# A hybrid decoder layer on one core: output product split by features, router product taken from h

### What does this kernel compute?

```python
r = head_norm(r, ret_g) * silu(rg)          # 4 heads of 64
d = head_norm(d, gdn_g) * silu(dz)          # 4 heads of 128
c = head_norm(c, hg_g) * silu(hgt)          # 4 heads of 64
mixed = concatenate([r, d, c], axis=-1)     # 1024 features
h = x + mixed @ w_out
hn = h * rsqrt(mean(h * h) + EPS) * ffn_gain
pg = softmax(hn @ w_rg)                     # 4 groups
el = hn @ w_re                              # 32 experts; top 2 of the chosen group
h = h + moe(hn)
out = rms_norm(h, final_gain)
```

### Which lines change?

Four things, all in the mixer.

- The features of the two side branches (retention and HGRN2, blocks 0, 1, 6, 7 of the concatenation) are gated, normed, transposed and multiplied with w_out on their own, ahead of those of the gated delta rule (blocks 2 to 5); both halves sum in the same accumulators. `sides` picks the two outer quarters. ScalarE squares the sides by itself (`rh_sq`).
- TensorE's tail is written anew around that, with the filler cut into other pieces.
- The router's product takes the transposes of h itself, not of the normed row; the root is applied when the logits are copied (`scale=r2`), which now wait for `hn_ready`. On VectorE the root over h and `hnb` come behind the two gain copies.
- The two loads of w_out stand behind units (1,1) and (1,2).

```diff
@@ -151,6 +151,11 @@
     return ap.unsqueeze(ap.ndim).to_broadcast(list(ap.shape) + [n])
 
 
+def sides(ap, n):
+
+    return ap.rearrange("p (a b) -> p a b", b=n)[:, ::3, :]
+
+
 def heads(ap, n):
 
     return ap.unsqueeze(1).to_broadcast([ap.shape[0], n, ap.shape[1]])
@@ -320,7 +325,7 @@
 
         PER = {"unit_used": 2 * NG, "proj_copied": NG, "xnT": 2, "xg": 2, "qk_sq": 2, "x_loaded": 16, "xres_loaded": 16, "rot_loaded": 16,
                "hn_stored": 32, "UT": LEVELS, "Z": LEVELS - 1, "Zs": LEVELS - 1, "dU": LEVELS - 1,
-               "tU": LEVELS - 1, "tconv": 3, "qktok": 2, "cb_in": 3, "taps": 3, "cy": 3, "cexp": 3, "cs": 3, "hKQ": 4, "tm": 2,
+               "tU": LEVELS - 1, "tconv": 3, "qktok": 2, "cb_in": 3, "taps": 3, "cy": 3, "cexp": 3, "cs": 3, "hKQ": 4, "tm": 2, "mT": 2,
                "t2": 2, "hA": 4, "hatt": 4, "T": LEVELS - 1}
 
         def at(name, i, k=None):
@@ -355,7 +360,7 @@
 
             return t * (2 * NG // 4) + (2 * n + half) // 4
 
-        DVE_LINKS, ACT_LINKS = 67, 2
+        DVE_LINKS, ACT_LINKS = 79, 2
         block = ctx.enter_context(nc.Block())
 
 
@@ -399,8 +404,8 @@
                     sp.dma_start(x_all[:, t, :], x_view[t]).then_inc(sem("x_all_loaded1"), 16)
             for n in range(NG):
                 load_w(1, n)
-                if n in (5, 6):
-                    load_w_out((n - 5) * KD // 2)
+                if n in (1, 2):
+                    load_w_out((n - 1) * KD // 2)
             with sp.Fori(2, NT) as t:
                 for n in range(NG):
                     load_w(t, n)
@@ -678,26 +683,35 @@
                 each_head(0, qkm, vn, "o2")
                 E.wait("keys", i)
                 each_head(3, kdec, vn, "dS")
+                E.wait("sides_mixed", i)
+                transposes(1, cols(obuf, 0, 2) + cols(obuf, 6, 2), "tm")
                 group(7, 5, 8)
-                group(8, 0, 5)
+                group(8, 0, 1)
+
+                def out_products(blocks, first):
+                    for n in range(2):
+                        for j, k in enumerate(blocks):
+                            last = t_.matmul(ps[4 + n][:, :], mT[:, k, :], wout[:, k, n * 512:(n + 1) * 512],
+                                             start=first and j == 0, stop=not first and j == 3)
+                    return last
+
+                pe.wait_ge(sem("w_out_loaded"), 32)
+                E.wait("od", i)
+                E.wait("mT", i, 1)
+                out_products((0, 1, 6, 7), True)
+                group(8, 1, 5)
 
                 E.wait("mixed", i)
-                transposes(1, cols(obuf, 0, 4), "tm")
-                transposes(2, cols(obuf, 4, 4), "tm")
+                transposes(2, cols(obuf, 2, 4), "tm")
                 group(8, 5, 8)
-                pe.wait_ge(sem("w_out_loaded"), 32)
                 E.wait("mT", i)
-                for n in range(2):
-                    for k in range(KD):
-                        last = t_.matmul(ps[4 + n][:, :], mT[:, k, :], wout[:, k, n * 512:(n + 1) * 512],
-                                         start=k == 0, stop=k == KD - 1)
-                last.then_inc(sem("wo"), 1)
-                group(9, 0, 7)
-
-                E.wait("hn_ready", i)
-                transposes(0, cols(hnb, 0, 4), "t2")
-                transposes(3, cols(hnb, 4, 4), "t2")
-                group(9, 7, 8)
+                out_products((2, 3, 4, 5), False).then_inc(sem("wo"), 1)
+                group(9, 0, 4)
+
+                E.wait("h_ready", i)
+                transposes(0, cols(hbuf[:, :], 0, 4), "t2")
+                transposes(3, cols(hbuf[:, :], 4, 4), "t2")
+                group(9, 4, 8)
                 E.wait("h2T", i)
                 for k in range(KD):
                     last = t_.matmul(ps[5][:, 32:68], mT[:, k, :], wr[:, k, :], start=k == 0, stop=k == KD - 1)
@@ -939,6 +953,8 @@
 
                 E.wait("hOU", i)
                 s.activation(obuf[:, 768:1024], ps[1][:, 0:256], ACT.Copy, scale=0.5).then_inc(sem("h_out"), 1)
+                E.wait("h_out", i)
+                s.activation(sides(hQ[:, 0:1024], 256), sides(obuf, 256), ACT.Square).then_inc(sem("rh_sq"), 1)
                 group(6)
                 E.wait("vnew", i)
                 s.activation(vn, b4(4), ACT.Copy).then_inc(sem("vn"), 1)
@@ -947,7 +963,7 @@
                     last = s.activation(S[:, h, :], S[:, h, :], ACT.Copy, scale=eGL[:, h:h + 1])
                 last.then_inc(sem("Sdec"), 1)
                 E.wait("od", i)
-                s.activation(hQ[:, 0:1024], obuf, ACT.Square).then_inc(sem("o_sq"), 1)
+                s.activation(hQ[:, 256:768], obuf[:, 256:768], ACT.Square).then_inc(sem("o_sq"), 1)
                 group(7)
                 group(8)
                 if nxt:
@@ -959,7 +975,8 @@
                 s.activation(hnb, hbuf[:, :], ACT.Square, accum_out=ss2).then_inc(sem("h_sq"), 1)
                 group(9)
                 E.wait("rt", i)
-                s.activation(lg[:, i, :], ps[5][:, 32:68], ACT.Copy).then_inc(sem("logits"), 1)
+                E.wait("hn_ready", i)
+                s.activation(lg[:, i, :], ps[5][:, 32:68], ACT.Copy, scale=r2).then_inc(sem("logits"), 1)
 
 
             act.wait_ge(sem("x_all_loaded0"), 16)
@@ -1291,33 +1308,40 @@
                 link(tt(three(he[:, 0:256], 2, P), three(ps[2][:, 0:256], 2, P), heads(cn("pair"), 2), ALU.mult))
                 link(tt(ShB, ShB, three(he[:, 0:256], 2, P), ALU.add))
 
+                E.wait("r_out", i)
+                E.wait("rh_sq", i)
+                gs = sides(gt, 256)
+                link(tt(gs, sides(obuf, 256), gs, ALU.mult))
+                hs = hQ[:, 0:1024].rearrange("p (a h c) -> p a h c", a=4, h=4)[:, ::3, :, :]
+                link(v.reduce_sum(sh[:, 0:8].rearrange("p (a h) -> p a h", a=2), hs, AX.X))
+                link(v.tensor_scalar(mh[:, 0:8], sh[:, 0:8], 1.0 / 64, EPS, ALU.mult, ALU.add))
+                rsqrt(mh[:, 0:8], rh[:, 0:8], th_[:, 0:8])
+                tt(obuf.rearrange("p (a h c) -> p a h c", a=4, h=4)[:, ::3, :, :],
+                   gt.rearrange("p (a h c) -> p a h c", a=4, h=4)[:, ::3, :, :],
+                   bc(rh[:, 0:8].rearrange("p (a h) -> p a h", a=2), 64), ALU.mult).then_inc(sem("sides_mixed"), 1)
+
                 od = three(obuf[:, 256:768], 4, P)
                 E.wait("o1", i)
                 link(tt(od, b4(5), bc(eG, P), ALU.mult))
                 E.wait("o2", i)
                 link(tt(od, od, b4(0), ALU.add))
-                E.wait("r_out", i)
-                E.wait("h_out", i)
                 tt(od, od, bc(sg4, P), ALU.mult).then_inc(sem("od"), 1)
                 E.wait("od", i)
-                tt(gt, obuf, gt, ALU.mult)
+                link(tt(gt[:, 256:768], obuf[:, 256:768], gt[:, 256:768], ALU.mult))
+                E.wait("tm", i, 1)
+                tt(mT.rearrange("p (a b) n -> p a b n", a=4)[:, ::3, :, :], ps[1].rearrange("p (a b n) -> p a b n", a=2, b=2),
+                   bc(sides(gmc, 2), P), ALU.mult).then_inc(sem("mT"), 1)
 
                 E.wait("o_sq", i)
-                link(v.reduce_sum(sh, hQ[:, 0:1024].rearrange("p (a b) -> p a b", a=16), AX.X))
-                link(v.reduce_sum(th_[:, 0:4], sh[:, 4:12].rearrange("p (a b) -> p a b", a=4), AX.X))
-                link(v.tensor_scalar(mh, sh, 1.0 / 64, EPS, ALU.mult, ALU.add))
-                link(v.tensor_scalar(mh[:, 4:12].rearrange("p (a b) -> p a b", a=4), bc(th_[:, 0:4], 2), 1.0 / P,
-                                     EPS, ALU.mult, ALU.add))
-                rsqrt(mh, rh, th_)
-                tt(obuf.rearrange("p (a b) -> p a b", a=16), gt.rearrange("p (a b) -> p a b", a=16), bc(rh, 64),
-                   ALU.mult).then_inc(sem("mixed"), 1)
+                link(v.reduce_sum(sh[:, 8:12], three(hQ[:, 256:768], 4, P), AX.X))
+                link(v.tensor_scalar(mh[:, 8:12], sh[:, 8:12], 1.0 / P, EPS, ALU.mult, ALU.add))
+                rsqrt(mh[:, 8:12], rh[:, 8:12], th_[:, 8:12])
+                tt(od, three(gt[:, 256:768], 4, P), bc(rh[:, 8:12], P), ALU.mult).then_inc(sem("mixed"), 1)
                 E.wait("dS", i)
                 E.wait("Sdec", i)
                 link(tt(S, S, b4(3), ALU.add))
-                E.wait("tm", i, 1)
-                tt(mT[:, 0:4, :], b4(1), bc(gmc[:, 0:4], P), ALU.mult)
                 E.wait("tm", i)
-                tt(mT[:, 4:8, :], b4(2), bc(gmc[:, 4:8], P), ALU.mult).then_inc(sem("mT"), 1)
+                tt(mT[:, 2:6, :], b4(2), bc(gmc[:, 2:6], P), ALU.mult).then_inc(sem("mT"), 1)
                 if not nxt:
 
                     pick(0, NT - 1)
@@ -1327,14 +1351,14 @@
                 E.wait("wo", i)
                 tt(hbuf[:, 0:512], hbuf[:, 0:512], ps[4][:, :], ALU.add)
                 tt(hbuf[:, 512:1024], hbuf[:, 512:1024], ps[5][:, :], ALU.add).then_inc(sem("h_ready"), 1)
+                E.wait("t2", i, 1)
+                tt(mT[:, 0:4, :], b4(0), bc(g2c[:, 0:4], P), ALU.mult)
+                E.wait("t2", i)
```

(5 more changed lines are left out.)

### What does the profiler show before the change?

The page is one execution under the profiler, slowest core; times in us unless marked ns, Lnnn a source line. Parts: engine busy times, 40 slices in busy tenths (PEclk is TensorE's granted clock), DMA queues, the critical chain, the costliest instruction groups (busy, mean ns, idle before and its releaser), DMA issues.

```text
span 1586.4 us, 37361 instructions
## 1 busy us (share of the span) xinstructions
PE 1401.7 (88%) x15110; PEld 864.4 (54%) x15110; DVE 682.5 (43%) x1857; ACT 480.0 (30%) x1315; POOL 243.9 (15%) x319
## 2 busy tenths in 40 slices
PE   7787989989999899899898755999999999999960
PEld 4364565555665665656555634555555555555530
DVE  1373384563753763746637556212211211211208
ACT  1652462641832824526418200011011011010102
POOL 0000100100000001001000002233344333344320
PEclk9899999999999999999999577999999999999985
DMA  9547445644645555455445031899999999999966
GB/s 380 222 155 285 147 166 179 208 151 164 241 139 189 184 172 175 164 179 205 155 166 197 36 158 61 356 414 402 399 395 402 405 392 394 394 395 394 402 239 273
DMA packets 57360, 401.95 MB, mean 253 GB/s; under 512 B 10376, under 2 KB 10568, under 8 KB 35440
## 3 DMA queue, kind: packets, MB, share of 16 engines
q1 hardware_dynamic: 42224, 363.72, 60.6%
q0 software_dynamic: 15104, 37.80, 6.5%
HBM read 380.87 MB, written 29.36 MB: 259 GB/s over the span
## 4 chain that ended last, share of the span: by engine, by line
PE 67%; DVE 13%; ACT 11%; DMA 5%; issue 4%; SPq 0%; POOL 0%; DVEq 0%; ACTq 0%; POOLq 0%
PE ps L750 21%; PE ps L531 14%; PE ps L768 10%; DVE big L1047 6%; PE duo L692 4%; PE ps L692 3%; ACT big L843 3%; PE duo L472 2%; DMA big<-in_w_in 2%; PE ps L467 2%; PE ps L646 1%; DMA big<-in_w_up 1%; ACT big L822 1%; PE duo L738 1%; PE ps L703 1%
## 5 line engine op out<-in xcount | busy, mean ns | idle before, releaser
L750 PE MATMUL ps<-big 128*32 128x256 f32 x6144 | 339.8, 381 | 2.5 <-DVE big L1047 2.1
L750 PEld LDWEIGHTS ps<-big 128*32 128x32 f32 x6144 | 199.2, 110 | 133.3 <-issue 6.7
L531 PE MATMUL ps<-big,xin 128*128 128x386 f32 (+1 forms) x672 | 270.9, 542 | 0.0
L531 PE MATMUL ps<-big 128*128 128x512 f32 (+2 forms) x608 | 211.7, 503 | 9.4 <-DMA big<-in_w_in 9.3
L1047 DVE TENSOR_TENSOR big<-big 128x256 f32<-128x256 f32 (+5 forms) x294 | 165.8, 588 | 66.0 <-ACT big L843 35.0
L768 PE MATMUL ps<-big 128*32 128x256 f32 x3072 | 172.4, 380 | 0.9 <-ACT big L1011 0.9
L531 PEld LDWEIGHTS ps<-big,xin 128*128 128x128 f32 x672 | 122.8, 195 | 88.3 <-issue 46.9
L531 PEld LDWEIGHTS ps<-big 128*128 128x128 f32 x608 | 115.2, 194 | 91.7 <-issue 79.7
L1467 DVE SCALAR_TENSOR_TENSOR big<-big,ps 128x128 f32<-128x128 f32 x96 | 27.7, 288 | 299.9 <-ACT big L1007 299.9
L768 PEld LDWEIGHTS ps<-big 128*32 128x32 f32 x3072 | 97.5, 110 | 66.0 <-issue 5.0
L1007 ACT ACTIVATE big<-ps 128x128 f32<-128x128 f32 x96 | 26.6, 277 | 337.0 <-PE ps L750 337.0
(11 more groups left out here) (235 smaller groups left out, 1577.0 us busy)
## 6 DMA issues: line engine op xcount, KB each, us to landing
big<-in_w_in SPq DMA_DIRECT2D x64, 1024.0 KB, 4.8
big<-in_w_gate SPq DMA_DIRECT2D x32, 2048.0 KB, 9.7
big<-in_w_up SPq DMA_DIRECT2D x32, 2048.0 KB, 14.5
big<-in_w_down SPq DMA_DIRECT2D x32, 2048.0 KB, 9.9
big<-in_w_in SPq DMA_DIRECT2D x64, 772.0 KB, 5.5
big<-in_w_in SPq DMA_DIRECT2D x32, 512.0 KB, 3.6
hn_rows<-big POOLq DMA_DIRECT2D x8, 1024.0 KB, 5.0
big<-y_rows SPq DMA_DIRECT2D x8, 1024.0 KB, 11.8
```

Source lines behind the costliest of these rows:

```text
L531: last = t_.matmul(ps[6 + n % 2][:, 0:w], x_src[:, k, :], wv[:, k % KH, :], start=k == 0, stop=k == KD - 1)
L750: last = t_.matmul(ps[GU[t]][TG * j:TG * (j + 1), 0:2 * HC], xT[:, k, TG * t:TG * (t + 1)], wgu[par][:, :, k, HC * j:HC * (j + 1)], start= ...
```

### How fast was the old version?

| what | value |
|---|---|
| time, median of 3 runs | 1584.86 us (1583.36 to 1585.97) |
| profiled execution | 1587.97 us |
| its span, first to last instruction | 1586.4 us |
| mean granted TensorE clock | 0.946 |
| TensorE busy | 1401.7 us (88%) |
| VectorE busy | 682.5 us (43%) |
| ScalarE busy | 480.0 us (30%) |
| GpSimd busy | 243.9 us (15%) |

### What did the forecast say?

TensorE's in-order queue, busy 88% of the span, was taken to bound the kernel. Terms of 13.3 + 7.2 + 8.4 + 2.5 = 31.4 us less gave a forecast median of 1553.5 us, range 1545 to 1567.

### Did it help?

New time over old: 0.9838, so faster.

| what | before | after |
|---|---|---|
| median | 1585.0 us (4 runs, 1583.36 to 1585.97) | 1559.34 us (4 runs, 1557.27 to 1560.46) |
| profiled execution, its span | 1587.97 and 1586.4 us | 1559.6 and 1558.0 us |
| granted clock | 0.946 | 0.952 |

The ratio is 0.9838, with a 95% interval of 0.9821 to 0.9855: 1.6% faster. From profile to profile it is 28.4 us less, where 31.4 were forecast. The table divides both amounts at the logits' copies of the tiles (ScalarE, L962 before, L979 after), which begin one tile's last step each.

A forecast was written before the change was run, and what follows sets the result against it.

The forecast's parts named there:

- w_out moved forward: Tile 0: earlier loads end TensorE's wait for w_out; 13.3 us gained, bounds nothing to 13.3.
- the rival that only moves the wait: Tile 0: w_in units queue behind w_out and TensorE stands mid-tile instead; 13.3 us less gained, 1566.8 us; 5%.
- Middle tiles, TensorE: TensorE's tail: waits before mixed's transposes and the router go; 1.03 us per tile, seven tiles 7.2 (5.5 to 11.9).
- The side branches on VectorE and ScalarE: Per tile, 4.4 us of new VectorE work hides where it waited for o1; cost nothing, uncovered 3.3 us.
- hn later, the logits' root: Tile tails: hn_ready comes before the router ends, so ScalarE's logits wait costs nothing; without cover 2.7 us a tile.
- Tile 7: Last tile, without projections as filler: logits 9.6 us earlier, 7.2 if the first products run slow; 8.4 taken.
- The clock: Stretch behind each tile's vb stall: half of seven tiles fall, 2.5 us gained; bounds 8.2 gained to 3.3 lost.
- the rival in which the clock falls in all seven tiles: Clock falls behind the vb stall in every one of seven tiles, 3.3 us lost: 1559.3 us; 14%.

The follow-up runs named there:

- the router part alone: Kernel before with only transposes of h for the router, root at the logits, norm behind the gain copies, group 9 cut 7 to 1: 1584.51 us, 0.9994.
- w_out alone: Kernel before with only the two loads of w_out moved to units (1,1) and (1,2): 1571.18 us, 0.9914.
- the moved loop: Changed kernel with 24 empty instructions in VectorE's setup, ahead of its loop over tiles: 1547.86 us, 0.9784 of before.

### Why was the prediction right, and where it was off?

- **w_out moved forward**: right, 13.3 against 13.1 for the load alone. Both loads issued when it said, and the rival that only moves the wait fell.
- **Middle tiles, TensorE**: the mechanism was right and the size a little low. From the end of dS to the transposes for the next tile's convolution, which stand right behind the router, it takes 32.87 us instead of 34.24 at the full clock (459.12 to 491.99 in tile 3 after, 256.05 to 290.29 in tile 1 before): 1.37 against 1.03.
- **The side branches on VectorE and ScalarE**: the step that failed, "Cost nothing". As busy time it held: the 4.4 us were hidden ahead of o1, with 0.46 us left (0.45 by the forecast's 133.35 and 133.8). But the step counted only what the new operations take, not what it takes to have them: they lengthened VectorE's loop body to 275 instructions, and each of six jumps back then cost VectorE 2.6 us and TensorE, net of the 1.1 us wait that it covered, about 1.04. That is 6.2 us in six tiles, more than the 5 us missing there: TensorE's own steps gave 2.0 more than forecast (1.37 for 1.03, six times), and the clock 0.8 less. Moving the loop's start and covering the wait each showed it.
- **hn later, the logits' root**: right. The logits are released by the router in the changed kernel; the run with the router part alone shows the cover that this needs.
- **Tile 7**: 7.78 against 8.4 between the two profiled executions. The one before had a long tile 7: 111.50 us, where the three other kernels with the same code there (8 or 24 empty instructions, w_out alone) took 109.17 to 110.02. Against those the change gave only 5.5 to 6.3, under the low bound of 7.2, so the size of this term is open by some 2 us. As forecast, the choice for tiles 0 to 6 is last, by 1.7 us (h's first addition at 912.75, the products' end at 911.05), and the first 16 products run slow (8.6 us from 893.86 to 902.46, against 7.03 in the earlier trace rows):

```profile
893.86 5.33 PE L694 MATMUL duo<-big 128*128 128x512 f32 x8 [2.23 <-DVE big L1064]
899.02 3.60 PE L694 MATMUL ps<-big 128*128 128x512 f32 x8
902.46 0.60 PE L472 MATMUL ps<-cst,big 128*128 128x128 f32 x4
```
```profile
907.45 3.60 PE L694 MATMUL ps<-big 128*128 128x512 f32 x8
912.75 0.69 DVE L1064 TENSOR_TENSOR hbuf<-hbuf,duo 128x512 f32<-128x512 f32 x1
```

- **The clock**: half was guessed, 2.5 us. Tiles 1, 2, 4 and 5 fell (108.6 to 108.8 us), 3 and 6 did not (107.0), so one of six fewer than before, about 1.7 us. Behind the logits 1.57 us came on top, the first 192 products of the experts in 10.57 us instead of 12.25. That is not the change's: the three kernels just named took 637.3 to 637.5 us there too. The two stretches behind the stall for vb, in tiles 2 and 3 (window, span of it, then busy time of each engine, clock, DMA):

```profile
313.00:317.00 4.00, 4.00 (x16) 2.95 (x15) 2.03 (x4) 1.60 (x6) 0.00 (x0) 0.57 0.04 17
```
```profile
421.00:425.00 4.00, 4.00 (x28) 3.43 (x28) 2.76 (x4) 2.34 (x7) 0.00 (x0) 1.00 0.25 102
```

Why one falls and the other holds stays open: the stall ahead of it is 2.66 us in tiles 2 and 3 after alike, and 2.67 in the moved loop, where no tile fell.

The total was 3.0 us less than forecast from profile to profile: 1.0 more in tile 0, 5.0 less in the middle tiles, 0.6 less in tile 7, 1.6 more behind them. The median, 1559.34, lies 5.8 above the forecast of 1553.5: 3.0 from that sum, and the other 2.8 since the profiled execution before stood 3.1 above its median, and the one after only 0.3. Those 3.1 are the long tile 7 and the slow start of the experts: against the profiled run with 8 empty instructions, 1.5 and 1.7 us. That 1559.34 is the time of the rival in which the clock falls in all seven tiles (1559.3) is a coincidence: two of six tiles held, and the missing time was the stall.

### What carries over to other kernels?

Where an edit lengthens the loop body of an engine, look at the first instruction of the next round: idle time put down to "issue" there, with more packets in that engine's queue of instructions, is a price that no operation's duration shows. It can go by moving the loop's start or by covering the first wait of the engine that depends on it. And a moved step takes its filler with it: the router part gained nothing with the old cut of group 9.

### What did the runs show of the hardware that was not expected?

A jump back cost nothing visible in the kernel before, nor with 8 instructions more in its loop body, and 2.6 to 2.9 us with 24 more, except where the loop began 24 instructions later; those 24 empty instructions ahead of the loop changed the time by 11.5 us (1559.34 to 1547.86), about half of it by the clock. The clock's falls behind a stall of 2.65 to 2.67 us do not follow from its length alone: 5 of 6 tiles before, 4 of 6 after, none in the moved loop. What else decides was not found.
